# Last stage of a decoder step: GpSimd adds the expert rows of the short token tile, VectorE those of the other four

## The chip, the cores and the metric

The kernel runs on one core of a Trainium2 chip. The metric is the device time of one execution in microseconds (us); less is better. A core has five engines with a queue of instructions each: TensorE (PE; PEld is its weight load), VectorE (DVE), ScalarE (ACT), GpSimd (POOL) and SyncE (SP), which here issues most DMA transfers. Engines wait for one another through semaphores only.

## What is computed

One inference step of a one-layer decoder for 576 tokens (512 of a prompt, 64 of eight samples) with 1024 channels: a state-space branch and an attention branch, merged, then a mixture of 32 experts of which each token uses two, then a final norm. The change is in the very last part. Cut to that, the reference is:

```python
# x: (576, 1024); out: expert outputs; two rows and two weights for each token
x = x + w[:, 0:1] * out[dest[:, 0]] + w[:, 1:2] * out[dest[:, 1]]
y = x * rsqrt(mean(x * x, axis=-1) + 1e-6) * g_final
```

## The kernel before

The kernel is written with an explicit queue of instructions for each engine and named semaphores; nothing reorders it. It runs five phases one after the other; the last one, `tail`, is made of three parts that each engine runs in this order: `merge` (projections, router), `experts` (a loop over blocks of 64 token slots; the experts' weights are streamed in) and `combine`. In `experts`, GpSimd writes each expert's output rows to a scratch tensor in device memory (`rows`, 2 x 576 rows: first all tokens' first choices, then their second ones) by indirect DMA.

`combine` handles the tokens in five tiles (`TILES`), four of 128 tokens and a short one of 64 (`ROWS`), so a tile is 128 or 64 partitions by 1024 channels, in fp32. `c.x2` holds the tokens before the experts, `c.wt` the two weights of each token, `R` the loaded rows, `g` the final gain, `y` the result.

- SyncE waits until all rows are stored, then issues ten loads, for each tile the rows of the first (j = 0) and second choice (j = 1), in the order of the tiles (line 2301). Each has its own semaphore in `r_in`. After that it waits for each tile's result and stores it (line 2304).
- VectorE adds the weighted rows of a tile into `c.x2` with two instructions that multiply and add in one (`add_rows`, line 2321). It runs one tile ahead: the adds of tile i + 1 stand in front of the norm of tile i. For the norm it turns the sum of squares into a mean (line 2334), waits for ScalarE's root, takes the reciprocal (line 2336) and scales the tile by it and by the gain (line 2337).
- ScalarE waits for a tile's adds, sums its squares (line 2311) and takes the root of the mean (line 2313).
- GpSimd has no part in `combine`.

The adds of VectorE are, for j = 0 and 1:

```python
dve.wait_ge(r_in[i][j], 16)
ins = dve.scalar_tensor_tensor(x, R[0:ROWS[i], i, j], c.wt[0:ROWS[i], j, i:i + 1], x, ALU.mult, ALU.add)
```

Two earlier phases matter for reading the rows below. In `project`, GpSimd rotates heads with two-input multiplies and adds (lines 558 to 563), while VectorE subtracts and multiplies (lines 391, 399). In `prompt`, GpSimd runs a scan of small two-input instructions (lines 1112 to 1115) while VectorE scales probabilities (line 1076).

Of the kernel before, what the change touches and what calls it, by code (L numbers as in the profile page):

```python
# [24 lines left out]
ALU = mybir.AluOpType  # L25
# [10 lines left out]
TILES = 5  # L36
ROWS = [P, P, P, P, NB * NT]
# [144 lines left out]
def local_tensor(nc, ctx, name, dt=F32):  # L182

    return ctx.enter_context(nc.sbuf_tensor("local_" + name, [P, LOCAL], dt))
# [2094 lines left out]
def combine(nc, c):  # L2279

    def sem(name):
        return c.sem("combine_" + name)

    region = Region(c.arena, AT_Z4, AT_KT)
    R = region.take([P, TILES, 2, D])
    g = Region(c.tail_local, 3072 + 3 * 2048, LOCAL).take([P, D])
    y = Region(c.arena, AT_KT, AT_XM).take([P, TILES, D])
    ss = Region(c.tail_local, 3072 + 4 * 2048, LOCAL).take([P, TILES])
    g_in, r_in, x_done, sq_done, y_done, stored = (
        sem("g_final_in"), [[sem(f"r_in{i}{j}") for j in range(2)] for i in range(TILES)], sem("c_x_done"),  # L2290
        sem("c_sq_done"), sem("c_y_done"), sem("c_stored"))
    mean_ready, root_done = sem("c_mean_ready"), sem("c_root_done")

    def sync(sp, n):
        sp.dma_start(g[:], c.d["g_final"]).then_inc(g_in, 16)
        for q in range(2):
            sp.wait_ge(c.y_stored[q], n * 16)
        for i in range(TILES):
            for j in range(2):
                at = j * TOK + i * P  # L2300
                sp.dma_start(R[0:ROWS[i], i, j], c.d["rows"][at:at + ROWS[i]]).then_inc(r_in[i][j], 16)
        for i in range(TILES):
            sp.wait_ge(y_done, i + 1)
            sp.dma_start(c.o["y"][i * P:i * P + ROWS[i]], y[0:ROWS[i], i]).then_inc(stored, 16)
        sp.wait_ge(stored, 16 * TILES)

    def scalar(act):
        for i in range(TILES):
            r = ROWS[i]
            act.wait_ge(x_done, i + 1)  # L2310
            act.activation(y[0:r, i], c.x2[0:r, i], ACT.Square, accum_out=ss[0:r, i:i + 1]).then_inc(sq_done, 1)
            act.wait_ge(mean_ready, i + 1)
            act.activation(ss[0:r, i:i + 1], ss[0:r, i:i + 1], ACT.Sqrt).then_inc(root_done, 1)

    def vector(dve):
        link = c.vsteps.on(dve)
        def add_rows(i):
            x = c.x2[0:ROWS[i], i]
            for j in range(2):
                dve.wait_ge(r_in[i][j], 16)  # L2320
                ins = dve.scalar_tensor_tensor(x, R[0:ROWS[i], i, j], c.wt[0:ROWS[i], j, i:i + 1], x, ALU.mult, ALU.add)  # L2321
                if j == 0:
                    link(ins)
            ins.then_inc(x_done, 1)

        dve.wait_ge(g_in, 16)
        add_rows(0)
        for i in range(TILES):
            r = ROWS[i]
            x, s = c.x2[0:r, i], ss[0:r, i:i + 1]  # L2330
            if i + 1 < TILES:
                add_rows(i + 1)
            dve.wait_ge(sq_done, i + 1)
            dve.tensor_scalar(s, s, 1.0 / D, EPS, ALU.mult, ALU.add).then_inc(mean_ready, 1)
            dve.wait_ge(root_done, i + 1)
            link(dve.reciprocal(s, s))
            dve.scalar_tensor_tensor(y[0:r, i], x, s, g[0:r], ALU.mult, ALU.mult).then_inc(y_done, 1)

    return sync, scalar, vector


def tail(nc, c):

    with ExitStack() as ctx:
        c.tail_local = local_tensor(nc, ctx, "tail")
        merge_sync, merge_gpsimd, merge_tensor, table_tensor, merge_scalar, merge_vector = merge(nc, c)
        experts_sync, experts_gpsimd, experts_tensor, experts_scalar, experts_vector = experts(nc, c, table_tensor)
        combine_sync, combine_scalar, combine_vector = combine(nc, c)

        block = ctx.enter_context(nc.Block())  # L2350

        @block.sync
        def _(sp):
            merge_sync(sp)
            n = experts_sync(sp)
            combine_sync(sp, n)

        @block.gpsimd
        def _(pool):
            merge_gpsimd(pool)  # L2360
            experts_gpsimd(pool)

        @block.tensor
        def _(pe):
            merge_tensor(pe)
            experts_tensor(pe)

        @block.scalar
        def _(act):
            merge_scalar(act)  # L2370
            experts_scalar(act)
            combine_scalar(act)

        @block.vector
        def _(dve):
            merge_vector(dve)
            experts_vector(dve)
            combine_vector(dve)


def build(nc, d, o):
# [3 lines left out]
    with ExitStack() as ctx:  # L2385
# [55 lines left out]
        for phase in (project, ssm_build, prompt, sample, tail):  # L2441
            if phase is prompt:
                c.attn_local = local_tensor(nc, attn, "attention")
            phase(nc, c)
            if phase is sample:
                attn.close()
            if phase is not tail:
                nc.clear_and_free_semaphores(taken)
                taken.clear()
                nc.all_engine_barrier()  # L2450
# [89 lines left out]
```

## Time and profile before

| | us |
|---|---|
| timed runs, median of 3 | 1269.45 |
| lowest and highest | 1266.18 and 1271.23 |
| the profiled execution | 1267.78 |
| its span, first to last instruction | 1266.1 |
| of this, after 1236 us (`combine`) | 30.1 |
| TensorE's granted clock, mean over the span | 0.907 |

The profile is of one execution, recorded by the hardware. Its rows give times in us from the start of the span, durations in us or, where marked or in groups of instructions, in ns. A name such as `arena<-scratch_rows` is what an instruction writes and reads; `128x1024` are partitions and elements of each. In brackets stands the time that the engine idled before, and what ended it. `SPq` is an issue of a transfer on SyncE's queue.

### The profile page before, as it was taken

The numbers are of one execution on the slowest core, as the hardware profiler recorded it, in microseconds if no ns is written. First come the engines' busy times: TensorE is split into PE (matmuls) and PEld (weight loads), VectorE is DVE, ScalarE is ACT, GpSimd is POOL, SyncE is SP. The second block draws the span as 40 slices with busy tenths as digits, with TensorE's granted clock in tenths as the row PEclk, the third lists the DMA queues.
The fourth block names the chain that finished last, engine by engine and source line by source line (L and its number), as shares of the span: only waits on it lengthen the run. The fifth ranks groups of instructions, "written<-read, shape, count | busy, mean of one in ns | idle before, by whom it ended". The sixth has DMA issues, their size and how long they took to land.

```text
span 1266.1 us, 17387 instructions
## 1 busy us (share of the span) xinstructions
PE 1056.5 (83%) x6715; PEld 667.5 (53%) x6715; DVE 405.6 (32%) x892; ACT 328.1 (26%) x666; POOL 252.4 (20%) x553
## 2 busy tenths in 40 slices
PE   5999999788987786989999589987788787878780
PEld 5999999556665554767644433333333333333230
DVE  4346536647835444422311431000000000000006
ACT  6332221446632222120011112222222121221122
POOL 0005960388841100000000011111110111111110
PEclk9999999879977877989999689999988899999795
DMA  8422334331027633750310769999999999999956
GB/s 338 140 68 70 107 120 163 103 147 36 2 78 229 188 112 148 306 224 1 141 58 34 300 268 404 397 405 407 404 405 401 405 401 401 402 403 407 413 202 228
DMA packets 74992, 299.64 MB, mean 237 GB/s; under 512 B 12470, under 2 KB 34870, under 8 KB 48406
## 3 DMA queue, kind: packets, MB, share of 16 engines
q1 hardware_dynamic: 65854, 279.89, 57.4%
q0 software_dynamic: 7904, 17.59, 4.3%
q8 instruction: 53, 0.87, 0.3%
q10 hardware_dynamic: 1152, 1.05, 0.3%
q14 instruction: 29, 0.24, 0.1%
HBM read 284.26 MB, written 25.05 MB: 244 GB/s over the span
## 4 chain that ended last, share of the span: by engine, by line
DMA 27%; PE 26%; DVE 3%; SPq 2%; issue 2%; ACT 1%; POOL 0%; POOLq 0%; ACTq 0%; DVEq 0%
DMA arena<-in_w_exp 14%; DMA local_tail<-in_w_exp 12%; PE ps L2163 6%; PE ps L1755 6%; PE ps L1734 3%; PE ps L2180 3%; PE ps L1695 2%; PE ps L1744 2%; SPq L2074 1%; PE ps L1711 1%; DVE arena L2321 1%; PE ps L2150 1%; PE ps L1706 1%; SPq L2069 1%; PE ps L1771 1%
## 5 line engine op out<-in xcount | busy, mean ns | idle before, releaser
L2163 PE MATMUL ps<-arena,local_tail 128*64 128x512 f32 x776 | 201.7, 611 | 26.5 <-DMA arena<-in_w_exp 21.9
L352 PE MATMUL ps<-local_project 128*128 128x288 f32 (+4 forms) x1608 | 207.2, 291 | 15.7 <-DVE local_project L490 11.8
L352 PEld LDWEIGHTS ps<-local_project 128*128 128x128 f32 (+1 forms) x1608 | 205.7, 185 | 16.8 <-DVE local_project L391 11.8
L2264 DVE SCALAR_TENSOR_TENSOR local_tail<-arena,ps 64x512 f32<-64x512 f32 x32 | 21.7, 679 | 430.6 <-ACT arena L2232 430.6
L2163 PEld LDWEIGHTS ps<-arena,local_tail 128*64 128x64 f32 x776 | 65.0, 140 | 133.1 <-issue 131.2
L2180 PE MATMUL ps<-arena 128*64 128x512 f32 x248 | 95.6, 724 | 33.1 <-DMA arena<-in_w_exp 16.9
L2180 PE MATMUL ps<-local_tail,arena 128*64 128x512 f32 x264 | 96.6, 694 | 13.1 <-DMA local_tail<-in_w_exp 13.1
L2105 POOL DMA_INDIRECT scratch_rows<-local_tail,arena x32 | 29.5, 923 | 389.6 <-ACT local_tail L2240 388.0
L2163 PE MATMUL ps<-local_tail 128*64 128x512 f32 x248 | 76.4, 595 | 3.5 <-DMA local_tail<-in_w_exp 3.5
L2240 ACT ACTIVATE local_tail<-ps 64x512 f32<-64x512 f32 x64 | 37.9, 593 | 156.2 <-PE ps L2180 155.4
L1755 PE MATMUL ps<-arena 128*128 128x512 f32 (+1 forms) x160 | 71.3, 606 | 1.0 <-DVE arena L1891 1.0
L2180 PEld LDWEIGHTS ps<-arena 128*64 128x64 f32 x248 | 28.2, 163 | 81.3 <-issue 81.0
L391 DVE TENSOR_TENSOR local_project<-arena,local_project 128x2048 fp32r<-128x2048 f32 (+1 forms) x15 | 35.6, 2374 | 66.9 <-ACT local_project L302 66.9
L2232 ACT ACTIVATE arena<-ps 64x512 f32<-64x512 f32 x32 | 18.9, 592 | 122.1 <-PE ps L2163 122.1
L1755 PEld LDWEIGHTS ps<-arena 128*128 128x128 f32 (+1 forms) x160 | 29.0, 183 | 40.6 <-issue 39.1
L2180 PEld LDWEIGHTS ps<-local_tail,arena 128*64 128x64 f32 x264 | 28.4, 156 | 36.1 <-issue 35.8
L2228 ACT ACTIVATE arena<-ps 128x256 f32<-128x256 f32 x32 | 12.3, 384 | 112.2 <-PE ps L2150 112.1
L2150 PEld LDWEIGHTS ps<-arena 64*128 64x128 f32 x297 | 24.7, 159 | 30.7 <-issue 25.2
L1269 PE MATMUL ps<-local_attention,arena 128*128 128x128 f32 x256 | 34.5, 297 | 7.4 <-DMA local_attention<-in_cache 5.9
L2163 PEld LDWEIGHTS ps<-local_tail 128*64 128x64 f32 x248 | 23.8, 137 | 28.1 <-issue 28.0
L1269 PEld LDWEIGHTS ps<-local_attention,arena 128*128 128x128 f32 x256 | 32.9, 211 | 8.5 <-DMA local_attention<-in_cache 6.3
L2101 POOL DMA_INDIRECT arena<-scratch_h,arena x32 | 30.1, 940 | 26.2 <-DVE arena L1999 16.0
(401 smaller groups left out, 1495.1 us busy)
## 6 DMA issues: line engine op xcount, KB each, us to landing
arena<-in_w_exp SPq DMA_DIRECT2D x128, 1024.0 KB, 29.1
local_tail<-in_w_exp SPq DMA_DIRECT2D x64, 1024.0 KB, 29.3
arena<-in_w_rest SPq DMA_DIRECT2D x9, 1024.0 KB, 5.7
local_attention<-in_cache SPq DMA_DIRECT2D x56, 128.0 KB, 2.6
arena<-in_w_wide SPq DMA_DIRECT2D x6, 1040.0 KB, 5.4
arena<-scratch_sig SPq DMA_DIRECT2D x2, 2304.0 KB, 13.7
arena<-in_x SPq DMA_DIRECT2D x2, 2048.0 KB, 11.8
arena<-in_cache SPq DMA_DIRECT2D x32, 128.0 KB, 2.5
```

Of the source, the lines that this page charges most:

```text
L352: mm = pe.matmul(out, stationary(s, k), moving(m, k), start=k == 0 and a == 0, stop=k == KD - 1 and a == 2)
L391: dve.tensor_tensor(W[:, n % 2, 1, :, 0:width], raw[:, n % 2, :, 0:width], W[:, n % 2, 0, :, 0:width].bitcast(F32), ALU.subtract).then_inc ...
L1269: mm = pe.matmul(c.ps[:, 5, quarter * P:(quarter + 1) * P], c.w1[:, s, j], mov, start=j == 0, stop=j == 7)
L1695: mm = pe.matmul(c.ps[:, 6 + u % 2, 0:HALF], w_attn[:, k, m * P:(m + 1) * P], c.aT[:, k, t], start=k == 0, stop=k == 3)
L1734: mm = pe.matmul(c.ps[:, 2 * e + u % 2, 0:HALF], w_glu[:, k, (4 * e + j) * P:(4 * e + j + 1) * P], yT[:, k, t], start=k == 0, stop=k == 3)
L1755: mm = pe.matmul(c.ps[0:ROWS[i], n, :], sig[:, k, i * P:i * P + ROWS[i]], w_out[:, k, n * 512:(n + 1) * 512], start=k == 0, stop=k == KD - 1)
L2101: pool.indirect_dma_start(X[:, q], None, c.d["h"], bass.IndirectOffsetOnAxis(ap=at.bitcast(U32), axis=0), bounds_check=TOK - 1, oob_is_err ...
L2105: pool.indirect_dma_start(c.d["rows"], bass.IndirectOffsetOnAxis(ap=at.bitcast(U32), axis=0), Y[:, q], None, bounds_check=2 * TOK - 1, oob ...
L2150: return pe.transpose(out, rows, ident) if k else pe.matmul(out, rows, ident, start=True, stop=True)
L2163: mm = pe.matmul(c.ps[SLOTS * u:SLOTS * (u + 1), BANKS[q][u], :], XT[:, 4 * half + k], c.sets[s][2 * half + u][:, k], start=half == 0 and ...
L2180: mm = pe.matmul(c.ps[SLOTS * h:SLOTS * (h + 1), 6 + h, :], HT[:, k], c.sets[s][4 + h][:, k], start=k == 0, stop=k == KE - 1)
L2240: act.activation(Y[:, q, h * 512:(h + 1) * 512], c.ps[SLOTS * h:SLOTS * (h + 1), 6 + h, :], ACT.Copy).then_inc(y_out, 1)
```

## The change

The adds of the short tile (tile 4) move from VectorE to GpSimd. GpSimd does them with four instructions: each of the two loaded row sets is multiplied by its weights in place as it arrives, then both are added to `c.x2`, one after the other. VectorE keeps the adds of tiles 0 to 3 and the norm of all five. The loads of tile 4's rows are issued second, between those of tile 0 and tile 1. ScalarE's squares of tile 4 and VectorE's norm of it wait for GpSimd.

```diff
+    BY_POOL = TILES - 1
+    pool_added, pool_done = sem("pool_added"), sem("pool_done")
...
-        for i in range(TILES):
+        for i in (0, BY_POOL) + tuple(range(1, BY_POOL)):
             for j in range(2):
                 at = j * TOK + i * P
                 sp.dma_start(R[0:ROWS[i], i, j], c.d["rows"][at:at + ROWS[i]]).then_inc(r_in[i][j], 16)
...
+    def gpsimd(pool):
+        r, i = ROWS[BY_POOL], BY_POOL
+        scaled = R[0:r, i]
+        for j in range(2):
+            pool.wait_ge(r_in[i][j], 16)
+            pool.tensor_scalar(scaled[:, j], scaled[:, j], c.wt[0:r, j, i:i + 1], None, ALU.mult).then_inc(pool_added, 1)
+        for j in range(2):
+            pool.wait_ge(pool_added, 2 + j)
+            add = pool.tensor_tensor(c.x2[0:r, i], c.x2[0:r, i], scaled[:, j], ALU.add)
+            add.then_inc(pool_added if j == 0 else pool_done, 1)
+
     def scalar(act):
         for i in range(TILES):
             r = ROWS[i]
-            act.wait_ge(x_done, i + 1)
+            if i < BY_POOL:
+                act.wait_ge(x_done, i + 1)
+            else:
+                act.wait_ge(pool_done, 1)
...
-            if i + 1 < TILES:
+            if i + 1 < BY_POOL:
                 add_rows(i + 1)
+            if i == BY_POOL:
+                dve.wait_ge(pool_done, 1)
             dve.wait_ge(sq_done, i + 1)
...
             experts_gpsimd(pool)
+            combine_gpsimd(pool)
```

## Rows read from the trace of the kernel before

**Rows 1.** busy us of PE, PEld, DVE, ACT, POOL; granted clock, DMA share, GB/s
```profile
1236.00:1266.10 30.10, 0.00 (x0) 0.00 (x0) 20.10 (x25) 7.61 (x16) 0.00 (x0) 0.50 0.68 235
```

**Rows 2.** timeline of all engines, 1236 us to the end: start, duration, instruction
```profile
1236.52 5.23 SPq L2301 DMA_DIRECT2D arena<-scratch_rows  x10
1240.38 2.60 DVE L2321 SCALAR_TENSOR_TENSOR arena<-arena 128x1024 f32<-128x1024 f32 x2 [17.21 <-DMA arena<-scratch_rows]
...
1243.47 2.63 DVE L2321 SCALAR_TENSOR_TENSOR arena<-arena 128x1024 f32<-128x1024 f32 x2 [0.48 <-DMA arena<-scratch_rows]
...
1256.50 2.58 DVE L2321 SCALAR_TENSOR_TENSOR arena<-arena 64x1024 f32<-64x1024 f32 x2
1259.01 0.14 DVE L2334 TENSOR_SCALAR local_tail<-local_tail 128x1 f32<-128x1 f32 x1
...
1259.29 1.04 ACT L2311 ACTIVATE arena<-arena 64x1024 f32<-64x1024 f32 x1
...
1261.41 1.28 DVE L2337 SCALAR_TENSOR_TENSOR arena<-arena,local_tail 64x1024 f32<-64x1024 f32 x1
```

**Rows 3.** chain that ended last, the step before tile 1's adds: start, duration
```profile
1237.37 6.08 DMA arena<-scratch_rows
```

**Rows 4.** row loads issued at 1236.52 and 1236.90: median us from issue to landing
```profile
arena<-scratch_rows SPq DMA_DIRECT2D x1, 512.0 KB, 3.8
...
arena<-scratch_rows SPq DMA_DIRECT2D x2, 512.0 KB, 4.2
```

**Rows 5.** the last two stores: busy by stretch, then median us to landing
```profile
1261.60:1262.90 1.30, 0.00 (x0) 0.00 (x0) 1.09 (x1) 0.00 (x0) 0.00 (x0) 0.50 0.92 372
...
1263.70:1265.10 1.40, 0.00 (x0) 0.00 (x0) 0.00 (x0) 0.00 (x0) 0.00 (x0) 0.50 0.88 187
...
out_y<-arena SPq DMA_DIRECT2D x4, 512.0 KB, 2.7
out_y<-arena SPq DMA_DIRECT2D x1, 256.0 KB, 2.9
```

**Rows 6.** timeline of GpSimd, instructions running alone
```profile
163.48 0.74 POOL L558 TENSOR_TENSOR arena<-arena 128x256 f32<-128x256 f32 x1
164.17 0.75 POOL L559 TENSOR_TENSOR arena<-arena 128x256 f32<-128x256 f32 x1
...
168.00 0.33 POOL L558 TENSOR_TENSOR arena<-arena 128x64 f32<-128x64 f32 x1
168.28 0.32 POOL L559 TENSOR_TENSOR arena<-arena 128x64 f32<-128x64 f32 x1
...
357.25 1.71 POOL L1131 COPY arena<-arena 128x1816 f32<-128x1816 f32 x1
```

**Rows 7.** timelines of GpSimd and VectorE near 287 us
```profile
287.04 0.25 POOL L1112 TENSOR_TENSOR local_attention<-arena 128x32 f32<-128x32 f32 x1
287.24 1.28 POOL L1113 TENSOR_TENSOR local_attention<-arena 128x32 f32<-128x32 f32 x1
...
287.19 1.23 DVE L1076 TENSOR_TENSOR local_attention<-local_attention 128x1024 f32<-128x1024 f32 x1
```

**Rows 8.** VectorE's subtraction of line 391, and both timelines near 122 us
```profile
L391 DVE TENSOR_TENSOR local_project<-arena,local_project x15: 2291/2326/2868, 8.6 to 201.7; 128x2048 fp32r<-128x2048 f32 x9, 128x2080 fp32r<-128x2080 f32 x6
...
121.92 2.87 DVE L391 TENSOR_TENSOR local_project<-arena,local_project 128x2048 fp32r<-128x2048 f32 x1 [3.75 <-ACT local_project L302]
...
121.91 0.74 POOL L558 TENSOR_TENSOR arena<-arena 128x256 f32<-128x256 f32 x1
122.60 2.79 POOL L559 TENSOR_TENSOR arena<-arena 128x256 f32<-128x256 f32 x1
```

**Rows 9.** VectorE and GpSimd together near 112 us, and VectorE's group alone
```profile
110.03 3.58 DVE L399 TENSOR_TENSOR arena<-arena 128x256 f32<-128x256 f32 x4
...
110.67 0.91 POOL L559 TENSOR_TENSOR arena<-arena 128x256 f32<-128x256 f32 x1
...
L579 DVE TENSOR_TENSOR arena<-arena 128x256 f32<-128x256 f32 x6 | 2.5, 421 | 0.1
```

More of the change, by code:

```diff
@@ L2337, in vector @@
             dve.scalar_tensor_tensor(y[0:r, i], x, s, g[0:r], ALU.mult, ALU.mult).then_inc(y_done, 1)
-    return sync, scalar, vector
+    return sync, gpsimd, scalar, vector
 def tail(nc, c):
@@ L2347, in tail @@
         experts_sync, experts_gpsimd, experts_tensor, experts_scalar, experts_vector = experts(nc, c, table_tensor)
-        combine_sync, combine_scalar, combine_vector = combine(nc, c)
+        combine_sync, combine_gpsimd, combine_scalar, combine_vector = combine(nc, c)
         block = ctx.enter_context(nc.Block())
```

## The prediction, made before the changed kernel had run

> **What bounds the kernel now.** I first read the busy time by stretch, to see how long the touched stage is and who works in it [rows 1]: the last 30.1 us belong to the combine stage alone. TensorE and GpSimd run nothing there, VectorE is busy 20.1 us of it and ScalarE 7.6. So nothing ahead of 1236 us can be touched, and at most some 26 us (1240 to 1266) are at stake, 2% of the span.
>
> Next the timeline of that stretch [rows 2]. The reader is to see three things. VectorE starts at 1240.38, when the first rows land, and from there is one chain with two short idle times: 0.48 us ahead of tile 1's adds, for a load, and 0.27 us in each tile for the root. A pair of adds takes about 2.6 us; the short tile's pair takes 2.58 although it has half the partitions. The last scaled tile is done at 1262.69 (1261.41 + 1.28), a store follows, the span ends at 1266.1. What delays VectorE delays the end one for one.
>
> Third, when rows land. The chain that ended last shows tile 1's first load, issued at 1237.37, landing 6.08 us later, at 1243.45 [rows 3]. The first load took 3.8 us and the first two 4.2 in the middle, so the second took 4.6 and landed at 1236.90 + 4.6 = 1241.5 [rows 4]. (1236.90 is one issue step after 1236.52; the ten issues take 5.23 us [rows 2].) All ten are issued by 1241.8, long before the first transfer ahead of them is through, so the order of issue is the order of landing.
>
> **What goes.** VectorE's two adds for tile 4: from 1256.50 to 1259.01, 2.5 us of the chain [rows 2]. The scaling of tile 3 is then followed directly by that of tile 4. ScalarE's squares for tile 4 (1.04 us and a short read of the sum) run today behind tile 3's reciprocal and scaling, from 1259.29, without holding VectorE up, and they will again. Gain: 2.5 us.
>
> **What is moved: the loads.** Two loads of 256 KB now stand ahead of tile 1's, for which VectorE already waits, so their whole time goes onto the chain. By bytes they cost as much as one 512 KB load. The rows say otherwise. At the end two stores stand alone: that of tile 3 moves 512 KB at 372 GB/s, in a stretch of 1.3 us with the DMA engines 0.92 busy; that of tile 4 moves 256 KB at 187 GB/s, in 1.4 us with them 0.88 busy [rows 5]. That is 1.2 us of full DMA time in either case, and the landing takes 2.9 us for the half against 2.7. So 64 partitions move at half the rate, and two such loads cost 2.5 us. I take 2.5, since these are transfers of the same tile shape and the same row length; the low end is 1.25, if loads go by bytes. Tile 1's first rows then land at 1245.95. Later tiles move by the same amount but are needed 6 us or more after tile 1.
>
> No row shows a load of 64 partitions alone. The Trainium skill, page "SBUF — State Buffer", section "Door 1: The DMA port swizzle", has partitions 0 to 63 reach only half of the DMA ports, for transfers in general; by that rule the 2.5 stands and the sum below is +3.8, by bytes alone the sum is +2.9. The trace agrees for the stores.
>
> **What is added: four GpSimd instructions.** GpSimd's queue is empty by then [rows 1], so its waits hold nothing up behind them. An add of two inputs with 256 elements per partition follows the one before after 0.70 us (163.48 to 164.17), with 64 elements after 0.28 (168.00 to 168.28) [rows 6]: 2.19 ns an element, so 1024 elements take 0.28 + 960 x 0.00219 = 2.38 us. The multiply by a column has one tensor input and no row of its own. The low bound is the copy, 1.71 us for 1816 elements [rows 6], 0.94 ns an element, some 1.05 us; the high bound is the two-input rate, 2.38. I take 1.05: it also reads one tensor and writes one. In all 6.9 us of GpSimd. Taken alone that is hidden: begun near 1243 it would end near 1251, and ScalarE asks for the result some 9 us later.
>
> **What it collides with.** Now the point that decides. In earlier stages GpSimd and VectorE work side by side, and the timeline shows what then happens. A GpSimd multiply of 32 elements takes 0.25 us alone and 1.28 when it begins just after a VectorE instruction of 1024 elements with two tensor inputs [rows 7]. The other way round, a VectorE subtraction of 2048 elements, 2.33 us in the middle, takes 2.87 when it starts with GpSimd's multiply running, and GpSimd's next one then takes 2.79 [rows 8]. With both queues full they alternate: four VectorE multiplies of 256 elements take 3.58 us, 0.895 each, against 0.42 alone [rows 9]. So each GpSimd instruction of 0.70 us [rows 6] put 0.47 on VectorE: its time less 0.23. VectorE's weighted adds read two tensors from the same memory and should behave so. A GpSimd add of 2.38 us then costs VectorE 2.15.
>
> On the chain: the loads of tile 4 land near 1243 and 1244.3. The multiplies run from 1243.0 to 1245.35 while VectorE waits for tile 1 anyway, so they cost nothing; without that gap they would cost 0.8 each. The first add starts at 1245.45 and holds until 1247.6 or so what VectorE wants from 1245.95: 1.65 us. VectorE does one add, then GpSimd's second add goes first: 2.15 us. After that GpSimd is done. Sum: 2.5 (loads) + 1.65 + 2.15 - 2.5 (adds removed) = **+3.8 us**. VectorE ends tile 1's adds near 1252.4 instead of 1246.1 (1243.47 + 2.63), and the rest follows 2.5 us shorter. The late step behind it is the last store, near 1266.5 instead of 1262.7. GpSimd is done near 1251, so the new waits of VectorE and ScalarE for it are free with some 9 us of cover; behind them stand only tile 4's root and scaling.
>
> The Trainium skill, page "SBUF — State Buffer", section "SBUF: two separate sides", calls the port pair of these two engines an exclusive lock, held for the whole instruction. By that, without the 0.23 us that the rows let overlap, the two adds would cost 0.23 more each and the sum would be about +4.3. The trace agrees that one waits for the other; the row's 0.895 us for a pair is less than 0.70 + 0.42, so I keep the row's price.
>
> **Rivals.** (a) Slower still: GpSimd multiplies at the two-input rate or worse. Two of 2.38 us reach from 1243.0 to 1247.75, beyond the gap, and both adds then fall between VectorE's later instructions: 2.5 + 1.8 + 2.15 + 1.7 - 2.5 = +5.65 us. At 3.5 us each it would be about +7.7, so it passes 0.5% (6.3 us) from about 2.75 us a multiply. For it: no row of this instruction on GpSimd. Against: the copy.
> (b) No collision, because half the partitions or a weighted add leave the engines apart. Then only the loads count: 2.5 - 2.5 = 0, or 1.25 - 2.5 = -1.25 us by bytes. Rows 7 to 9 speak against it; that none shows a weighted add beside GpSimd leaves room.
> (c) Collision, with loads that go by bytes: tile 1 lands at 1244.7, the multiplies just end then, and 1.25 + 0.3 + 2.15 + 1.7 - 2.5 = +2.9.
> (d) It does what its form says: loads hidden, GpSimd hidden, -2.5 us. The 0.48 us that VectorE waits for tile 1 already excludes it nearly.
>
> **The numbers.** The profiled execution took 1267.78 us, 1.7 of them outside its span and untouched, so its own forecast is 1271.6; the three timed runs have the median 1269.45, which would give 1273.25. I put the time between, at 1272.4. Chances: forecast 0.45, (a) 0.18, (b) 0.2, (c) 0.14, (d) 0.03. The runs scatter from 1266.18 to 1271.23, and 0.5% (6.3 us) is about what a measurement can tell from no change. Of (a) about a third passes it, of the forecast about a tenth by scatter, and little of (c): slower 0.12. Faster by 6.3 us is no case at all, only scatter: 0.02. Within 0.5%: 0.86. The range: from -1.25 on the mean of the four times (1268.7), 1267.4, less a little scatter, 1267.0; up to +5.65, 1274.3, with scatter 1276.0.
>
> **What would show it.** In the profile after, VectorE's idle time ahead of tile 1's adds for a load should be some 3 us instead of 0.48; a GpSimd multiply near 1 us, an add near 2.4 or longer where it waits; one or two of VectorE's weighted adds at 3 us or more instead of 1.28, or a gap ahead of them; the scalings of tiles 3 and 4 only 1.8 us apart; the last store issued 3 to 4 us later after the first row load than today's 26.2. If VectorE's adds all keep 1.28 us while GpSimd works, the step on collision is wrong; if tile 1's rows land only 1.25 us later, that on the loads.

## The result, and the profile after

The changed kernel takes 1274.32 us in the median of 20 runs, the kernel before 1270.83 in the median of 20. The ratio, estimated over all runs, is 1.0033, with a 95% interval from 1.002 to 1.0047. That is 4.2 us slower (0.0033 x 1270.83; the medians alone differ by 3.5), inside the 0.5% that I had called no change, and clear of zero. The forecast was +3.8 us. Its time, 1272.4, was too low by 1.9 us mainly because the kernel before came out at 1270.83 and not at the 1268.6 (1272.4 - 3.8) that I had built on.

The interval, 2.5 to 6.0 us, holds the forecast's sum and those of rivals (a) and (c) alike, so only the stage itself can tell them apart. From here on, *stage* means the time from the issue of the first row load to the end of the last scaling on VectorE, in one profiled execution. Before, it is 1262.69 - 1236.52 = 26.17 us [rows 2].

The timeline of the changed kernel, SyncE and VectorE, at the start and the end of the stage:

```profile
1239.17 5.16 SPq L2303 DMA_DIRECT2D arena<-scratch_rows  x10
1242.95 1.28 DVE L2337 SCALAR_TENSOR_TENSOR arena<-arena 128x1024 f32<-128x1024 f32 x1 [17.13 <-DMA arena<-scratch_rows]
1245.36 1.29 DVE L2337 SCALAR_TENSOR_TENSOR arena<-arena 128x1024 f32<-128x1024 f32 x1 [1.13 <-DMA arena<-scratch_rows]
...
1264.92 1.28 DVE L2355 SCALAR_TENSOR_TENSOR arena<-arena,local_tail 128x1024 f32<-128x1024 f32 x1
...
1266.74 1.28 DVE L2355 SCALAR_TENSOR_TENSOR arena<-arena,local_tail 128x1024 f32<-128x1024 f32 x1
...
1268.54 1.27 DVE L2355 SCALAR_TENSOR_TENSOR arena<-arena,local_tail 64x1024 f32<-64x1024 f32 x1
```

The stage is 1268.54 + 1.27 - 1239.17 = 30.64 us, 4.47 longer. (It begins 2.65 us later than before. Nothing in front of it was changed, and that point varies between executions: in the profiles of the runs below it lies between 1235.90 and 1246.54.) At the end, the three last scalings follow one another after 1.8 us: VectorE's adds for tile 4 are gone. In the kernel before, the scalings of tiles 2 and 3 were

```profile
1255.30 1.28 DVE L2337 SCALAR_TENSOR_TENSOR arena<-arena,local_tail 128x1024 f32<-128x1024 f32 x1
...
1259.61 1.28 DVE L2337 SCALAR_TENSOR_TENSOR arena<-arena,local_tail 128x1024 f32<-128x1024 f32 x1
```

and that of tile 4 followed at 1261.41 [rows 2]. So the gap that closed lies between tiles 2 and 3, from 4.31 to 1.82 us. My prediction named tiles 3 and 4; these were 1.80 us apart already. At the start VectorE idles 1.13 us ahead of tile 0's second add, where it had not idled before.

GpSimd's four instructions in the same timeline, one by one, two multiplies and two adds:

```profile
1246.28 3.09 POOL L2314 TENSOR_SCALAR arena<-arena 64x1024 f32<-64x1024 f32 x1 [9.02 <-DMA arena<-scratch_rows]
...
1249.37 2.97 POOL L2314 TENSOR_SCALAR arena<-arena 64x1024 f32<-64x1024 f32 x1
...
1252.42 3.27 POOL L2317 TENSOR_TENSOR arena<-arena 64x1024 f32<-64x1024 f32 x1
...
1255.77 3.20 POOL L2317 TENSOR_TENSOR arena<-arena 64x1024 f32<-64x1024 f32 x1
```

And VectorE's adds of tiles 1 and 2, one by one:

```profile
1248.34 1.28 DVE L2337 SCALAR_TENSOR_TENSOR arena<-arena 128x1024 f32<-128x1024 f32 x1 [1.69 <-DMA arena<-scratch_rows]
...
1249.69 1.99 DVE L2337 SCALAR_TENSOR_TENSOR arena<-arena 128x1024 f32<-128x1024 f32 x1
...
1253.42 3.36 DVE L2337 SCALAR_TENSOR_TENSOR arena<-arena 128x1024 f32<-128x1024 f32 x1
...
1256.81 3.24 DVE L2337 SCALAR_TENSOR_TENSOR arena<-arena 128x1024 f32<-128x1024 f32 x1
```

The reader is to see the pairs of times. Tile 1's first add begins while GpSimd's first multiply runs, and takes its 1.28 us. Its second begins 0.32 us after GpSimd's second multiply and takes 1.99. Tile 2's two adds meet GpSimd's two adds and take 3.36 and 3.24: VectorE waits inside them. No semaphore is part of that wait, so the opening's sentence that engines wait for one another through semaphores only does not hold here. This gives the whole difference:

- tile 1's adds begin 1248.34 - 1239.17 = 9.17 us after the first issue, 6.95 before [rows 2]: +2.22, the loads;
- tile 1's pair takes 3.34 us, 2.63 before [rows 2]: +0.71, the multiplies;
- tile 2's pair takes 6.64 us; undisturbed pairs take 2.60: +4.04, GpSimd's adds;
- tile 4's adds are gone: -2.5.

The sum is +4.47 us, all of it.

The loads, by stretches of 1 us (the last two columns are the DMA engines' busy share and GB/s):

```profile
1242.00:1243.00 1.00, 0.00 (x0) 0.00 (x0) 0.05 (x1) 0.00 (x0) 0.00 (x0) 0.50 1.01 393
...
1244.00:1245.00 1.00, 0.00 (x0) 0.00 (x0) 0.23 (x1) 0.00 (x0) 0.00 (x0) 0.50 1.04 213
1245.00:1246.00 1.00, 0.00 (x0) 0.00 (x0) 0.64 (x1) 0.00 (x0) 0.00 (x0) 0.50 1.07 217
...
1247.00:1248.00 1.00, 0.00 (x0) 0.00 (x0) 0.00 (x0) 0.98 (x3) 1.00 (x1) 0.50 1.02 406
```

While tile 4's rows arrive, from 1244 to 1246, the engines are as busy as ever and move 213 and 217 GB/s; around it, with 128 partitions, it is 393 and 406. The stores at the end of the kernel before had shown the same for 64 partitions [rows 5]. The Trainium skill, page "SBUF — State Buffer", section "Door 1: The DMA port swizzle", lets partitions 0 to 63 reach half of the ports; by these rates the trace agrees.

### The profile page after: what moved, and what is told of

Same layout as the page of the kernel before. It is cut to its first block, busy times and chain, and to the rows that moved or that the text cites. A ratio compares the mean times of both kernels' runs of the same rounds, so it can differ in the third digit from the quotient of the medians.

```text
span 1273.2 us, 17391 instructions
## 1 busy us (share of the span) xinstructions
PE 1055.0 (83%) x6715; PEld 668.9 (53%) x6715; DVE 407.9 (32%) x890; ACT 328.0 (26%) x666; POOL 264.3 (21%) x557
## 3 DMA queue, kind: packets, MB, share of 16 engines
q10 hardware_dynamic: 1152, 1.05, 0.3%
## 4 chain that ended last, share of the span: by engine, by line
DMA 27%; PE 25%; DVE 3%; issue 2%; SPq 2%; ACT 1%; POOL 0%; POOLq 0%; DVEq 0%; ACTq 0%
DMA local_tail<-in_w_exp 14%; DMA arena<-in_w_exp 12%; PE ps L1755 6%; PE ps L2163 5%; PE ps L2180 3%; PE ps L1734 3%; PE ps L1695 2%; PE ps L1744 2%; SPq L2074 1%; DVE arena L2337 1%; PE ps L1706 1%; PE ps L1711 1%; PE ps L2150 1%; SPq L2069 1%; PE ps L1771 1%
## 5 line engine op out<-in xcount | busy, mean ns | idle before, releaser
L1269 PE MATMUL ps<-local_attention,arena 128*128 128x128 f32 x256 | 37.9, 316 | 9.5 <-DMA local_attention<-in_cache 8.0
L1269 PEld LDWEIGHTS ps<-local_attention,arena 128*128 128x128 f32 x256 | 36.4, 229 | 10.6 <-DMA local_attention<-in_cache 8.4
```

Of the source, the lines that this page charges most:

```text
L1269: mm = pe.matmul(c.ps[:, 5, quarter * P:(quarter + 1) * P], c.w1[:, s, j], mov, start=j == 0, stop=j == 7)
```

## The experiments

Each was run once, with a profile; only the one with TensorE was timed many times. All stages are measured as above.

**Only the order of the loads.** The kernel before, in which VectorE adds all five tiles:

```diff
-        for i in range(TILES):
+        for i in (0, TILES - 1) + tuple(range(1, TILES - 1)):
```

> The kernel before with only the order of the loads changed: tile 4's rows second, VectorE still adds all five tiles. Read in the stage: from the issue of the first row load to the end of the last scaling, 26.2 us before and 30.6 after the change. My theory (a half-size load takes as long as a full one): tile 1's first rows start to be added 9.2 us after the first issue instead of 6.95, as in the changed kernel, all adds take 1.28 us, and the stage takes 26.2 + 2.2 = 28.4. Rival (the late rows of tile 1 come from GpSimd's work): 6.95 + 1.25 at most, and 27.4 or less.

SyncE's issues, then VectorE's adds of tiles 1 and 2 and the last scaling:

```profile
1238.85 5.10 SPq L2301 DMA_DIRECT2D arena<-scratch_rows  x10
...
1248.09 2.62 DVE L2321 SCALAR_TENSOR_TENSOR arena<-arena 128x1024 f32<-128x1024 f32 x2 [1.63 <-DMA arena<-scratch_rows]
...
1252.45 2.60 DVE L2321 SCALAR_TENSOR_TENSOR arena<-arena 128x1024 f32<-128x1024 f32 x2
...
1266.03 1.28 DVE L2337 SCALAR_TENSOR_TENSOR arena<-arena,local_tail 64x1024 f32<-64x1024 f32 x1
```

Tile 1's adds begin 9.24 us after the first issue, and the stage takes 1266.03 + 1.28 - 1238.85 = 28.46 us. Without any GpSimd work, the early half-size loads alone cost 2.3 us, as my theory had it and 1.1 us beyond the rival's bound of 27.4.

**Without GpSimd's work.** The changed kernel, in which GpSimd only waits for the rows:

```diff
-            pool.tensor_scalar(scaled[:, j], scaled[:, j], c.wt[0:r, j, i:i + 1], None, ALU.mult).then_inc(pool_added, 1)
...
-            add = pool.tensor_tensor(c.x2[0:r, i], c.x2[0:r, i], scaled[:, j], ALU.add)
```

> The changed kernel without GpSimd's four instructions, and without the waits for them; tile 4 is normalised without its experts' rows. My theory (VectorE's long adds are waits for GpSimd): every add takes 1.28 us, the loads still cost 2.2, and the stage takes 30.6 - 4.8 = 25.9 us, about as long as before (26.2 + 2.2 - 2.5). Rival (the adds are slowed by the loads in flight, or by something else in the new order): one pair of adds still takes 6 us or more and the stage some 30.6.

```profile
1236.81 5.09 SPq L2303 DMA_DIRECT2D arena<-scratch_rows  x10
...
1246.32 2.63 DVE L2328 SCALAR_TENSOR_TENSOR arena<-arena 128x1024 f32<-128x1024 f32 x2 [1.92 <-DMA arena<-scratch_rows]
...
1250.69 2.60 DVE L2328 SCALAR_TENSOR_TENSOR arena<-arena 128x1024 f32<-128x1024 f32 x2
...
1261.77 1.28 DVE L2344 SCALAR_TENSOR_TENSOR arena<-arena,local_tail 64x1024 f32<-64x1024 f32 x1
```

The adds of tiles 1 and 2 take 2.63 and 2.60 us a pair, and the stage 1261.77 + 1.28 - 1236.81 = 26.24 us. So VectorE's long adds are GpSimd's doing, not that of the loads or the order. The 0.3 us above the expected 25.9 stand ahead of tile 1, which here begins 9.51 us after the first issue. The run also says what the change could have given at best in this order of loads: nothing.

**GpSimd alone.** VectorE waits for GpSimd ahead of tile 1's adds:

```diff
+        pool.wait_ge(x_done, 1)
...
+            if i == 0:
+                dve.wait_ge(pool_done, 1)
             if i + 1 < BY_POOL:
                 add_rows(i + 1)
```

> The changed kernel, with VectorE made to wait for GpSimd ahead of tile 1's adds, and GpSimd for VectorE's adds of tile 0, so that neither works beside the other. It prices GpSimd's four instructions alone. My theory: an add takes 2.4 us instead of 3.2, all of VectorE's adds take 1.28. For the multiply the forecast's price is 1.05 us (then 2 of the 3.0 us in the changed kernel are waits); the rival's is the two-input rate, 2.4 or more. The stage takes 7.1 + two multiplies + 4.8 + 2.6 + 14.1: 30.7 us with the first, 33.4 with the second.

```profile
1235.90 5.08 SPq L2303 DMA_DIRECT2D arena<-scratch_rows  x10
...
1243.08 2.85 POOL L2315 TENSOR_SCALAR arena<-arena 64x1024 f32<-64x1024 f32 x1 [9.09 <-DVE arena L2338]
...
1245.92 2.83 POOL L2315 TENSOR_SCALAR arena<-arena 64x1024 f32<-64x1024 f32 x1
...
1248.84 4.74 POOL L2318 TENSOR_TENSOR arena<-arena 64x1024 f32<-64x1024 f32 x2
...
1269.04 1.28 DVE L2356 SCALAR_TENSOR_TENSOR arena<-arena,local_tail 64x1024 f32<-64x1024 f32 x1
```

An add takes 4.74 / 2 = 2.37 us, as forecast (2.38). A multiply takes 2.85 and 2.83 us alone: not the copy's rate, and slower than an add with two tensor inputs. The stage takes 1269.04 + 1.28 - 1235.90 = 34.42 us, above both expectations, because the second of them had reckoned 2.4 us a multiply. On the multiply's price the rival was right and my forecast wrong.

**The multiplies on ScalarE.**

```diff
-            pool.tensor_scalar(scaled[:, j], scaled[:, j], c.wt[0:r, j, i:i + 1], None, ALU.mult).then_inc(pool_added, 1)
...
+            act.activation(R[0:r, i, j], R[0:r, i, j], ACT.Copy, scale=c.wt[0:r, j, i:i + 1]).then_inc(pool_added, 1)
```

> The changed kernel with the two multiplies of tile 4 on ScalarE, so that GpSimd does only the two adds. My theory: the two adds meet VectorE's adds of tile 1 and cost about 2.1 us each, so the stage takes 25.9 + 4.2 = 30.1 us; the multiplies cost little in the changed kernel, since VectorE waits for loads during most of them. Rival (each of the four GpSimd instructions costs VectorE the same): half of the 4.8 us goes, 28.3.

GpSimd's two adds, and VectorE's adds of tile 1, which they meet:

```profile
1245.56 2.33 POOL L2314 TENSOR_TENSOR arena<-arena 64x1024 f32<-64x1024 f32 x1 [11.26 <-ACT arena L2321]
...
1247.97 3.20 POOL L2314 TENSOR_TENSOR arena<-arena 64x1024 f32<-64x1024 f32 x1
...
1245.61 3.37 DVE L2338 SCALAR_TENSOR_TENSOR arena<-arena 128x1024 f32<-128x1024 f32 x1 [1.84 <-DMA arena<-scratch_rows]
...
1249.01 3.24 DVE L2338 SCALAR_TENSOR_TENSOR arena<-arena 128x1024 f32<-128x1024 f32 x1
```

GpSimd's first add begins 0.05 us ahead of VectorE's, takes its 2.33 us, and VectorE's takes 3.37; then GpSimd's second waits for that and takes 3.20, and VectorE's second waits for this and takes 3.24. The pair takes 6.64 us, 4.04 more than undisturbed, the same as in the changed kernel, and the stage 1265.07 + 1.28 - 1236.21 = 30.14 us, as expected. Taking away the multiplies, 5.7 of GpSimd's 10.4 us, won 0.5 us. What costs is the adds, 2.02 us each on VectorE.

**The multiply in halves**, with GpSimd alone as in the third run. It tells whether 2.84 us is a price per element or a fixed one:

```diff
+            for h in range(2):
+                half = scaled[:, j, h * 512:(h + 1) * 512]
+                mul = pool.tensor_scalar(half, half, c.wt[0:r, j, i:i + 1], None, ALU.mult)
```

> GpSimd alone again, with each multiply of 1024 elements split into two of 512. The multiply took 2.84 us alone. If that is a price per element (2.7 ns), each half takes 1.4 us and the four 5.7 as before; if it is a fixed cost of 1.8 us and the copy's 0.94 ns an element, each half takes 2.3 us and the four 9.2.

```profile
1248.95 1.57 POOL L2317 TENSOR_SCALAR arena<-arena 64x512 f32<-64x512 f32 x1 [8.80 <-DVE arena L2341]
...
1250.51 1.55 POOL L2317 TENSOR_SCALAR arena<-arena 64x512 f32<-64x512 f32 x1
```

A half takes 1.56 us. From 512 to 1024 elements it is 1.28 us more: 2.5 ns an element, with some 0.28 us fixed. So it is in the main a price per element; the fixed 1.8 us of the other expectation would have made a half 2.3 us.

**Only the multiplies, against VectorE.** GpSimd begins when tile 1's adds are done and does no adds:

```diff
+        pool.wait_ge(x_done, 2)
...
-        for j in range(2):
-            pool.wait_ge(pool_added, 2 + j)
-            add = pool.tensor_tensor(c.x2[0:r, i], c.x2[0:r, i], scaled[:, j], ALU.add)
```

> The changed kernel with GpSimd doing only the two multiplies, begun when VectorE has done tile 1's adds, so that they meet VectorE's scaling of tile 0 and adds of tile 2; tile 4 is normalised without its experts' rows. If a multiply holds VectorE up for its whole time, as an add does, the stage takes 26.2 + 5 = 31 us. If it holds VectorE up only for the part in which it reads, about 0.7 us each as in the changed kernel, it takes 27.6.

The two multiplies, then VectorE's scaling of tile 0 and its two adds of tile 2:

```profile
1251.44 2.85 POOL L2315 TENSOR_SCALAR arena<-arena 64x1024 f32<-64x1024 f32 x1 [13.88 <-DVE arena L2332]
...
1254.28 3.24 POOL L2315 TENSOR_SCALAR arena<-arena 64x1024 f32<-64x1024 f32 x1
...
1251.87 1.75 DVE L2348 SCALAR_TENSOR_TENSOR arena<-arena,local_tail 128x1024 f32<-128x1024 f32 x1
...
1253.55 1.27 DVE L2332 SCALAR_TENSOR_TENSOR arena<-arena 128x1024 f32<-128x1024 f32 x1
...
1254.86 2.02 DVE L2332 SCALAR_TENSOR_TENSOR arena<-arena 128x1024 f32<-128x1024 f32 x1
```

The scaling is ready at 1251.87 and takes 0.47 us more than its 1.28, so it gets going 0.90 us after the multiply's start at 1251.44. The multiply goes on until 1254.28, and the add that begins at 1253.55 takes 1.27 us: undisturbed. The second multiply first waits 0.39 us for that add (3.24 instead of 2.85) and then costs the next add 0.74 us: this gets going 1.32 us after the multiply's start, 0.93 after the end of the multiply's wait. So a multiply holds VectorE up only in its first 0.9 to 1.0 us, although it runs for 2.8; the stage takes 1265.36 + 1.28 - 1239.47 = 27.17 us, nearer the second expectation than the first. What the multiply does in the rest of its time, these runs don't show.

**GpSimd writes only.** Four fills of the same shape in place of the four instructions:

```diff
+            pool.memset(R[0:r, i, j], 0.0).then_inc(pool_added, 1)
...
+            pool.memset(R[0:r, i, j], 1.0)
```

> The changed kernel with GpSimd's four instructions replaced by four that only fill tile 4's row buffer with a constant, of the same 64x1024 shape; tile 4 is normalised without its experts' rows. Two of the four meet VectorE's adds. If any GpSimd instruction holds VectorE up, the stage takes 26.2 + 0.8 to 1.7 us; if only one that reads this memory does, every add takes 1.28 us and the stage 26.2, as without GpSimd's work.

The last two fills, and VectorE's adds of tile 1 in the same time:

```profile
1251.72 1.85 POOL L2316 MEMSET arena<- 64x1024 f32 x2
...
1251.85 2.63 DVE L2333 SCALAR_TENSOR_TENSOR arena<-arena 128x1024 f32<-128x1024 f32 x2 [2.17 <-DMA arena<-scratch_rows]
```

They run side by side and neither is longer; the stage takes 1267.30 + 1.28 - 1242.66 = 25.92 us. So not every GpSimd instruction holds VectorE up: the multiplies and adds, which read, do; the fills, which only write, do not. (Without GpSimd's work the stage took 26.24, so 0.3 us between two executions is no difference.) The Trainium skill, page "SBUF — State Buffer", section "SBUF: two separate sides", says of VectorE's instructions with two inputs that they conflict only with GpSimd operations that read this memory; the 2.63 us of the pair agree. The same section has the lock held for the whole instruction; the run before shows otherwise for the multiply, 0.90 us of its 2.85, and the measurement decides.

**Tile 4 on TensorE.** The kernel before, in which GpSimd does nothing; TensorE adds tile 4's tokens and its two row sets, each through a diagonal matrix, and the rows are loaded fourth:

```diff
-        for i in range(TILES):
+        for i in (0, 1, 2, BY_PE, 3):
...
+        terms = [(c.k("ident")[0:r, 0:r], c.x2[0:r, i])] + [(diag[0:r, j], R[0:r, i, j]) for j in range(2)]
+        for k, (lhs, rhs) in enumerate(terms):
+            if k:
+                pe.wait_ge(r_in[i][k - 1], 16)
+            for h in range(2):
+                mm = pe.matmul(c.ps[0:r, 2 + h, :], lhs, rhs[:, h * 512:(h + 1) * 512], start=k == 0, stop=k == 2)
...
+            act.activation(diag[0:r, j], c.k("ident")[0:r, 0:r], ACT.Copy, scale=c.wt[0:r, j, i:i + 1]).then_inc(diag_done, 1)
```

> Tile 4's sum on TensorE instead of GpSimd: its tokens and its two row sets, each through a diagonal matrix of weights, are added up in the matrix engine's accumulator, from which ScalarE and VectorE read. ScalarE builds the two diagonals while the stage waits for its rows. Tile 4's rows are loaded fourth, ahead of tile 3's. My theory (the loss is GpSimd on VectorE's memory port and the early half-size loads): VectorE's adds all take 1.28 us, tile 1's begin 6.95 us after the first load issue as before, and the stage takes 26.2 - 2.5 = 23.7 us; the whole time is some 2.5 us below the kernel before, a ratio near 0.998. Rival (any engine that does tile 4 beside VectorE costs as much): the stage takes 26 us or more.

SyncE's issues, VectorE's adds of tiles 0 and 1, TensorE's products of the rows, VectorE's adds of tile 3, the last scaling:

```profile
1246.54 5.20 SPq L2305 DMA_DIRECT2D arena<-scratch_rows  x10
...
1250.45 5.27 DVE L2342 SCALAR_TENSOR_TENSOR arena<-arena 128x1024 f32<-128x1024 f32 x4 [17.26 <-DMA arena<-scratch_rows]
...
1259.14 7.08 PE L2319 MATMUL ps<-arena,local_tail 64*64 64x512 f32 x8 [13.40 <-DMA arena<-scratch_rows]
...
1261.79 2.60 DVE L2342 SCALAR_TENSOR_TENSOR arena<-arena 128x1024 f32<-128x1024 f32 x2
...
1268.54 1.28 DVE L2360 SCALAR_TENSOR_TENSOR arena<-ps,local_tail 64x1024 f32<-64x1024 f32 x1
```

VectorE's first four adds run without a gap, 5.27 us; tile 3's pair runs within TensorE's 7.08 us and takes its undisturbed 2.60. The stage takes 1268.54 + 1.28 - 1246.54 = 23.28 us, 2.9 less than before and 7.4 less than with GpSimd. Of the 2.9, the adds are 2.5. The other 0.4 us is the idle time ahead of tile 1's adds, 0.48 before [rows 2] and gone here; it is also gone in the next run, whose loads stand in the order of the kernel before (four adds in 5.12 us from 1241.68), so it varies between executions. Timed beside the kernel before, the ratio is 0.9979, with an interval from 0.9957 to 1.0001: the 2.7 us of that agree with the stage, but the interval just reaches no change.

**GpSimd with the loads in the old order.**

```diff
-        for i in (0, BY_POOL) + tuple(range(1, BY_POOL)):
+        for i in range(TILES):
```

> The changed kernel with the loads in the order of the tiles again, so tile 4's rows land last, some 15 us after the first load issue, and GpSimd's four instructions (2.84 us a multiply, 2.33 an add alone) run at the end. My theory: no cost of early loads, but GpSimd's 10.5 us and its waits now end near 26.5 us, after VectorE has nothing else to do, and tile 4's square, root and scaling follow: the stage takes about 30 us, as in the changed kernel. Rival (GpSimd's length is hidden wherever it stands): without the 2.2 to 2.6 us of the early loads, some 28.

GpSimd's multiplies and adds, and VectorE's first step of tile 4's norm:

```profile
1252.98 3.88 POOL L2314 TENSOR_SCALAR arena<-arena 64x1024 f32<-64x1024 f32 x1 [17.22 <-DMA arena<-scratch_rows]
...
1256.86 3.86 POOL L2314 TENSOR_SCALAR arena<-arena 64x1024 f32<-64x1024 f32 x1
...
1260.81 4.74 POOL L2317 TENSOR_TENSOR arena<-arena 64x1024 f32<-64x1024 f32 x2
...
1266.84 0.15 DVE L2352 TENSOR_SCALAR local_tail<-local_tail 64x1 f32<-64x1 f32 x1 [6.76 <-ACT arena L2327]
```

VectorE idles 6.76 us for tile 4; the stage takes 1267.44 + 1.28 - 1237.68 = 31.04 us. That is 1 us more than I had expected: GpSimd's four instructions, 10.4 us alone, take 12.57 here (1260.81 + 4.74 - 1252.98), since each multiply begins 0.1 us behind a VectorE instruction with two inputs and waits some 1.0 us for it. Of the two orders run with all four instructions, the early rows delay tile 1 and the late rows leave GpSimd on the path; an order between them was run only with the multiplies on ScalarE, below.

**GpSimd adds only, rows loaded fourth**, the multiplies on ScalarE ahead of tile 2's squares:

```diff
-        for i in (0, BY_POOL) + tuple(range(1, BY_POOL)):
+        for i in (0, 1, 2, BY_POOL, 3):
```

> The kindest form for GpSimd: ScalarE multiplies tile 4's rows, ahead of tile 2's squares, GpSimd does only the two adds, and tile 4's rows are loaded fourth, where they delay nothing. My theory (each GpSimd add of 1024 elements costs VectorE 2.0 us wherever it meets VectorE's weighted adds): 23.3 us, as with TensorE, plus 4.0 for the two adds: 27.3, still above the 26.2 of the kernel before. Rival (with the early loads gone and the multiplies moved, the 2.5 us of adds removed show): 24 us.

GpSimd's adds, VectorE's adds of tile 3, its scaling of tile 2, and the last scaling:

```profile
1254.11 6.04 POOL L2314 TENSOR_TENSOR arena<-arena 64x1024 f32<-64x1024 f32 x2 [17.64 <-ACT arena L2322]
...
1253.38 4.56 DVE L2342 SCALAR_TENSOR_TENSOR arena<-arena 128x1024 f32<-128x1024 f32 x2
...
1258.47 2.76 DVE L2360 SCALAR_TENSOR_TENSOR arena<-arena,local_tail 128x1024 f32<-128x1024 f32 x1
...
1263.56 1.28 DVE L2360 SCALAR_TENSOR_TENSOR arena<-arena,local_tail 64x1024 f32<-64x1024 f32 x1
```

The pair takes 4.56 us instead of 2.60 and the scaling 2.76 instead of 1.28: 3.4 us for two GpSimd adds. The stage takes 1263.56 + 1.28 - 1238.37 = 26.47 us. I had expected 27.3; the second add met the short steps around the root in part, so less of it fell on VectorE. By these lines the 2.5 us of removed adds don't pay, even here, for the two that GpSimd does. The stage alone would not show it: 26.47 is 0.3 us above the 26.17 before, no more than two executions differ.

## Why the prediction came out right, and where it was off

**The adds removed** were put at 2.5 us, and 2.5 closes the sum. Where they stood was misread: between the scalings of tiles 2 and 3, not of 3 and 4.

**The loads** were put at 2.5 us; 2.22 in the changed kernel, 2.3 with the order alone. That 64 partitions load at half the rate was argued from two stores; the rows of 213 and 217 GB/s now show it for loads. By bytes it would have been 1.25, as in rival (c). One step on the way failed without cost: all ten loads were to be issued "long before the first transfer ahead of them is through" and to land in order, so that only tile 1 would wait, some 3 us. The first load lands at 1240.3 (1236.52 + 3.8 [rows 4]), before the last is issued. And in every run with tile 4's loads second, VectorE idles for tile 0's second rows too, 0.42 to 1.43 us, although these were issued ahead of tile 4's. In the changed kernel it is 1.13 us there and 1.69 ahead of tile 1: together the forecast's 3.

**GpSimd's adds** were put at 1.65 + 2.15 = 3.8 us of VectorE's time; they cost 4.04. Each costs 2.02, less than its 2.37 alone. So the row's price of 2.15, with 0.23 us of overlap, was nearer than the whole instruction. The place was wrong: they met tile 2's adds, not tile 1's, because the multiplies took longer.

**The multiply** was the step that failed: "it also reads one tensor and writes one", so the copy's rate, 1.05 us. It takes 2.84. Rival (a) had a price of 2.38 or more and +5.65 us from it; the price was right and the sum was not, since it let a multiply hold VectorE up for its whole time, and it does so for some 0.9 us. The cost is 0.71 us where I had 0: the first multiply fell into VectorE's waits for loads, the second met tile 1's second add. Two errors thus nearly cancelled: a multiply almost three times as long, which holds VectorE up for a third of itself. That the sum came within 0.7 us of the stage's 4.47 is in this part luck. The 1.05 us was wrong as the instruction's time and happens to be near the 0.9 us of its hold; why, these runs don't show.

**The cover** of the new waits was put at 9 us. GpSimd ends at 1255.77 + 3.20 = 1258.97, and ScalarE comes to tile 4's squares at 1266.41: 7.4 us were left. The waits cost nothing, as forecast.

Rival (b), no collision, and (d), everything hidden, fell: the run without GpSimd's work is what (b) describes, and it takes 26.24 us, not 30.64.

## What to carry to other kernels

Work given to GpSimd can cost VectorE more than it takes off it when both read the same memory: price each GpSimd instruction by what it makes VectorE's two-input instructions wait (here 2.0 us for an add that saves 1.25), not by whether GpSimd is idle. Before moving a transfer forward, ask what waits for the one that it overtakes, and read its price from a transfer of the same partitions, not from its bytes. Another idle engine, here TensorE with diagonal weights, took the same work and left VectorE's adds beside it at 2.60 us a pair.

## What the runs showed of the hardware that I had not expected

GpSimd's multiply by a column takes 2.5 ns an element (1.56 us for 512, 2.84 for 1024), more than its add of two tensors (2.37 us for 1024) and far from its copy [rows 6]. It holds VectorE up only in its first 0.9 to 1.0 us. And GpSimd's fills, 0.94 us each, don't hold VectorE up at all.
